# Scoring both softmax components side by side into three bank pairs, with the linear branch weighed by GpSimd

### Which function is being tuned?

```python
s = jnp.einsum('bqhcd,bkhcd->bhcqk', qi, k)      # two components c of 64 values
p = jax.nn.softmax(s, axis=-1)
a = p[:, :, 0] - lam * p[:, :, 1]
o = jnp.einsum('bhqk,bkhv->bqhv', a, v)
...
go = rmsnorm(go, gla_norm_w) * jax.nn.silu(gr)   # the linear branch, weighed in the same stage
```

### What does the change do?

A turn's two components are issued alternately (the long part of both, then the short part of both) and signalled once. The score units rotate through three bank pairs instead of two. The product with the values moves to the head of TensorE's loop iteration, ahead of the scores; the transposes keep the last place. Their buffer shrinks from two banks to one, and the meta columns go into the bank of the output, so the transposes also wait until the output before has been taken. VectorE takes both maxima ahead of the difference and takes the output one iteration earlier. The weighing of the linear branch moves from VectorE (16 pieces, 4 products) to GpSimd (12 operations on 512 columns, before it splits the next stage's first weights). ScalarE's order is untouched.

```diff
--- before.py
+++ after.py
@@ -990,19 +990,21 @@
         diffed, a_turned, aT_ready = s.sem("diffed"), s.sem("a_turned"), s.sem("aT_ready")
         o_done, o_taken = s.sem("o_done"), s.sem("o_taken")
         vec, own_squared = s.sem("vector_steps"), s.sem("own_squared")
+        root_ready, weighed = s.sem("root_ready"), s.sem("weighed")
         ident = const[:, CONSTS["ident"][0]:CONSTS["ident"][1]]
 
         turns = [(hd, t) for hd in range(DA_HEADS) for t in range(NT)]
 
         def pair(r, c):
 
-            return 2 * c
+            return 2 * ((2 * r + c) % 3)
 
         def scores_of(r, c):
             return bank[:, pair(r, c):pair(r, c) + 2, :].rearrange("p b n -> p (b n)")[:, 0:TM]
 
 
-        O_BANK, M_BANK, W_BANK = 4, 5, 6
+        O_BANK, W_BANK = 6, 7
+        meta_turned = bank[0:META, O_BANK, DA_V:DA_V + P]
         LINEAR_FROM = 4
         block = s.block()
 
@@ -1016,6 +1018,14 @@
         @block.gpsimd
         def _(pool):
             ring.open_raw(pool)
+            chain = Chain(pool, weighed)
+            pool.wait_ge(root_ready, 1)
+            for t in range(NT):
+                o = mix_g[:, t, :].rearrange("p (h v) -> p h v", h=GLA_HEADS)
+                scale = root[:, t * GLA_HEADS:(t + 1) * GLA_HEADS].unsqueeze(2)
+                chain(pool.tensor_tensor(o, o, scale.to_broadcast([P, GLA_HEADS, GLA_DV]), ALU.mult))
+                chain(pool.tensor_tensor(o, o, norm_w[:, :].unsqueeze(1).to_broadcast([P, GLA_HEADS, GLA_DV]), ALU.mult))
+                pool.tensor_tensor(mix_g[:, t, :], mix_g[:, t, :], gr[:, t, :], ALU.mult)
             for n in range(SLOTS - 1):
                 ring.take_lo(pool, n, n)
 
@@ -1041,8 +1051,8 @@
                     act.wait_ge(a_turned, e + 1)
                     if e >= 2:
                         act.wait_ge(o_done, e - 1)
-                    act.activation(aTm[:, e % 2, :], bank[0:META, M_BANK, 0:P], ACT.Copy)
-                    act.activation(aT[:, e % 2, :], bank[:, W_BANK + e % 2, :], ACT.Copy).then_inc(aT_ready, 1)
+                    act.activation(aTm[:, e % 2, :], meta_turned, ACT.Copy)
+                    act.activation(aT[:, e % 2, :], bank[:, W_BANK, :], ACT.Copy).then_inc(aT_ready, 1)
                 if r == 1:
                     act.wait_ge(mean, 1)
                     act.activation(root[:, :], ss[:, :], ACT.Sqrt).then_inc(rooted, 1)
@@ -1076,27 +1086,6 @@
             pe.wait_ge(q_ready, DA_HEADS)
             pe.wait_ge(k_ready, DA_HEADS + 1)
             for r in range(len(turns) + 3):
-                if r < len(turns):
-                    hd, t = turns[r]
-                    for c in range(2):
-                        u = 2 * r + c
-                        if r:
-                            pe.wait_ge(exped, u - 1)
-                        cc = slice(c * DA_DIM, (c + 1) * DA_DIM)
-                        b = pair(r, c)
-                        pe.matmul(bank[:, b, :], qT[cc, hd, t * P:(t + 1) * P], kT[cc, hd, 0:BANK],
-                                  start=True, stop=True)
-                        pe.matmul(bank[:, b + 1, 0:TM - BANK], qT[cc, hd, t * P:(t + 1) * P],
-                                  kT[cc, hd, BANK:TM], start=True, stop=True).then_inc(scored, 1)
-                if 2 <= r <= len(turns) + 1:
-                    e = r - 2
-                    pe.wait_ge(diffed, e + 1)
-                    pe.wait_ge(aT_ready, e)
-                    pe.transpose(bank[0:META, M_BANK, 0:P], a[:, e % 2, 0:META], ident)
-                    for kt in range(NT):
-                        last = pe.transpose(bank[:, W_BANK + e % 2, kt * P:(kt + 1) * P],
-                                            a[:, e % 2, META + kt * P:META + (kt + 1) * P], ident)
-                    last.then_inc(a_turned, 1)
                 if r >= 3:
                     e = r - 3
                     hd = turns[e][0]
@@ -1109,6 +1098,28 @@
                         last = pe.matmul(o, aT[:, e % 2, kt * P:(kt + 1) * P],
                                          v[:, kt, hd * DA_V:(hd + 1) * DA_V], start=False, stop=kt == NT - 1)
                     last.then_inc(o_done, 1)
+                if r < len(turns):
+                    hd, t = turns[r]
+                    if r:
+                        pe.wait_ge(exped, 2 * r - 1)
+                    for part in range(2):
+                        keys = slice(part * BANK, min((part + 1) * BANK, TM))
+                        for c in range(2):
+                            cc = slice(c * DA_DIM, (c + 1) * DA_DIM)
+                            last = pe.matmul(bank[:, pair(r, c) + part, 0:keys.stop - keys.start],
+                                             qT[cc, hd, t * P:(t + 1) * P], kT[cc, hd, keys], start=True, stop=True)
+                    last.then_inc(scored, 1)
+                if 2 <= r <= len(turns) + 1:
+                    e = r - 2
+                    pe.wait_ge(diffed, e + 1)
+                    pe.wait_ge(aT_ready, e)
+                    if e:
+                        pe.wait_ge(o_taken, e)
+                    pe.transpose(meta_turned, a[:, e % 2, 0:META], ident)
+                    for kt in range(NT):
+                        last = pe.transpose(bank[:, W_BANK, kt * P:(kt + 1) * P],
+                                            a[:, e % 2, META + kt * P:META + (kt + 1) * P], ident)
+                    last.then_inc(a_turned, 1)
 
         @block.vector
         def _(dve):
@@ -1128,16 +1139,6 @@
                 chain(dve.tensor_reduce(ss[:, :], sq[:, :, :], AX.X, ALU.add))
                 dve.tensor_scalar(ss[:, :], ss[:, :], 1.0 / GLA_DV, EPS, ALU.mult, ALU.add).then_inc(mean, 1)
 
-            def weigh_linear(r):
-
-                n, t = r, r // GLA_HEADS
-                o = mix_g[:, t, r % GLA_HEADS * GLA_DV:(r % GLA_HEADS + 1) * GLA_DV]
-                last = dve.scalar_tensor_tensor(o, o, root[:, n:n + 1], norm_w[:, :], ALU.mult, ALU.mult)
-                if r % GLA_HEADS == GLA_HEADS - 1:
-                    chain(last)
-                    dve.tensor_tensor(mix_g[:, t, :], mix_g[:, t, :], gr[:, t, :], ALU.mult)
-
-
             def take_output(e):
                 hd, t = turns[e]
                 dve.wait_ge(o_done, e + 1)
@@ -1146,17 +1147,18 @@
 
             def maximum(r, c):
                 u = 2 * r + c
-                dve.wait_ge(scored, u + 1)
+                dve.wait_ge(scored, r + 1)
                 if u >= 4:
                     dve.wait_ge(exped, u - 3)
                 dve.tensor_reduce(nmax[:, u % 4:u % 4 + 1], scores_of(r, c), AX.X, ALU.max, negate=True)\
                     .then_inc(maxed, 1)
 
             for r in range(len(turns) + 4):
-                if r >= 4:
-                    take_output(r - 4)
+                if 3 <= r < len(turns) + 3:
+                    take_output(r - 3)
                 if r < len(turns):
                     maximum(r, 0)
+                    maximum(r, 1)
                 if 1 <= r <= len(turns):
                     e = r - 1
                     o = 2 * (e % 2)
@@ -1168,15 +1170,11 @@
                     chain(dve.tensor_tensor(inv[:, o + 1:o + 2], inv[:, o + 1:o + 2], lam[:, 0:1], ALU.mult))
                     dve.scalar_tensor_tensor(a[:, e % 2, :], p[:, e % 2, 1, :], inv[:, o + 1:o + 2],
                                              a[:, e % 2, :], ALU.mult, ALU.add).then_inc(diffed, 1)
-                if r < len(turns):
-                    maximum(r, 1)
                 if r == 0:
                     norm_sums()
                 if r == LINEAR_FROM:
                     dve.wait_ge(rooted, 1)
-                    chain(dve.reciprocal(root[:, :], root[:, :]))
-                if LINEAR_FROM <= r:
-                    weigh_linear(r - LINEAR_FROM)
+                    dve.reciprocal(root[:, :], root[:, :]).then_inc(root_ready, 1)
 
 
 
```

### What does the profiler show before the change?

One profiled execution on the slowest core, in us unless ns is written; L12 is line 12 of the kernel. 1 busy time (PEld: TensorE's weight loads), 2 busy tenths in 40 slices (PEclk: granted clock), 3 DMA queues, 4 the chain that ended last, 5 costly groups with the idle time before them and its releaser, 6 DMA issues.

```text
span 2671.5 us, 33623 instructions
## 1 busy us (share of the span) xinstructions
PE 2598.5 (97%) x12573; PEld 2128.0 (80%) x12573; DVE 1542.6 (58%) x3293; ACT 933.0 (35%) x1470; POOL 1009.1 (38%) x615
## 2 busy tenths in 40 slices
PE   8999989999999999999999999999999999999998
PEld 7776678888888888888888888877977777788886
DVE  4235636999688522225888888844974445433322
ACT  4223533333344322223333333443234532422212
POOL 4320110389888888604777777110240000000000
PEclk9998799999999999999999999999999999999999
DMA  5210036845657666658999999832332123233321
GB/s 155 70 32 32 10 128 215 251 119 143 144 126 193 194 147 146 146 164 301 371 369 372 366 372 370 280 104 74 81 87 56 40 79 134 79 95 101 96 95 71
DMA packets 330945, 427.86 MB, mean 160 GB/s; under 512 B 58720, under 2 KB 246912, under 8 KB 330272
## 3 DMA queue, kind: packets, MB, share of 16 engines
q1 hardware_dynamic: 271392, 358.39, 41.5%
q0 software_dynamic: 59392, 67.34, 10.3%
HBM read 362.59 MB, written 63.05 MB: 159 GB/s over the span
## 4 chain that ended last, share of the span: by engine, by line
PE 79%; DVE 3%; ACT 2%; issue 1%; DVEq 0%; ACTq 0%
PE bank L208 25%; PE bank L211 25%; PE bank L212 25%; DVE s_wl L2539 1%; PE bank L1684 1%; PE bank L2477 1%; PE bank L1667 1%; ACT s_wh L2200 1%; PE bank L2452 0%; PE bank L2435 0%; PE bank L2475 0%; DVE s_score L2590 0%; ACT s_junk L374 0%; DVE s_best L2586 0%; ACT L2216 0%
## 5 line engine op out<-in xcount | busy, mean ns | idle before, releaser
L1723 DVE TENSOR_TENSOR pe_wl<-pe_raw,pe_wh 128x1024 fp32r<-128x1024 f32 x272 | 354.5, 1305 | 366.5 <-ACT pe_wh L1583 350.6
L1513 POOL DMA_INDIRECT scratch_sums<-pe_pick,pe_cell_u x256 | 429.9, 1679 | 78.1 <-issue 77.6
L208 PE MATMUL bank<-pe_xh,pe_wh 128*128 128x512 f32 x1152 | 453.2, 393 | 1.3 <-DVE pe_xl L451 1.3
L212 PE MATMUL bank<-pe_xh,pe_wl 128*128 128x512 f32 x1152 | 448.7, 389 | 0.0
L211 PE MATMUL bank<-pe_xl,pe_wh 128*128 128x512 f32 x1152 | 448.5, 389 | 0.0
L1583 ACT ACTIVATE pe_wh<-pe_raw 128x1024 fp32r<-128x1024 f32 x272 | 288.0, 1059 | 304.3 <-PE bank L212 269.1
L2539 DVE TENSOR_TENSOR s_wl<-s_raw,s_wh 128x1024 fp32r<-128x1024 f32 x143 | 192.9, 1351 | 278.8 <-ACT s_wh L2200 277.4
L208 PE MATMUL bank<-pe_wh,pe_hh 128*128 128x512 f32 x768 | 298.8, 389 | 0.0
L211 PE MATMUL bank<-pe_wl,pe_hh 128*128 128x512 f32 x768 | 298.8, 389 | 0.0
L212 PE MATMUL bank<-pe_wh,pe_hl 128*128 128x512 f32 x768 | 298.8, 389 | 0.0
L208 PEld LDWEIGHTS bank<-pe_xh,pe_wh 128*128 128x128 f32 x1152 | 216.4, 188 | 46.3 <-issue 1.2
(11 more groups left out here) (450 smaller groups left out, 4659.9 us busy)
## 6 DMA issues: line engine op xcount, KB each, us to landing
pe_raw<-in_peer_u SPq DMA_DIRECT2D x128, 512.0 KB
pe_raw<-in_peer_v SPq DMA_DIRECT2D x128, 512.0 KB
scratch_hidden<-pe_a_out SPq DMA_DIRECT2D x128, 256.0 KB
pe_a_in<-scratch_hidden SPq DMA_DIRECT2D x128, 192.0 KB
s_raw<-in_w_in SPq DMA_DIRECT2D x48, 512.0 KB, 3.8
s_raw<-in_w_gate_up SPq DMA_DIRECT2D x44, 512.0 KB, 4.0
scratch_sums<-pp_zeros SPq DMA_DIRECT2D x16, 1024.0 KB, 6.3
pe_added_gate<-scratch_sums SPq DMA_DIRECT2D x32, 512.0 KB
```

The source lines that it names most:

```text
L208: first = pe.matmul(out, lhs[0], rhs[0], start=start, stop=False, skip_group_check=skip)
L212: return pe.matmul(out, lhs[1], rhs[0], start=False, stop=stop, skip_group_check=skip)
L1513: pool.indirect_dma_start(cells, bass.IndirectOffsetOnAxis(ap=cell_u[:, t, at:at + 1], axis=0), pick[:, t, 2, at:at + 1], None, compute_op ...
L1723: dve.tensor_tensor(wl[:, i % RING, :], raw[:, i % RAW, :], wh[:, i % RING, :].bitcast(F32), ALU.subtract).then_inc(S["w_lo"], 1)
```

### What were the times without the change?

| what | before |
|---|---|
| median time, three runs | 2672.76 us (2666.61 to 2675.47) |
| the profiled execution's own time | 2673.47 us |
| its span | 2671.5 us |
| first exponential of the attention | starts at 240.9 us |
| last softmax difference (line 1169) | starts at 317.0 us |
| last product with the values | ends at 327.8 us |
| 240 to 260 us: PE, DVE, ACT busy, clock | 16.77, 12.07, 10.25 of 20 us, 0.57 |
| 300 to 318 us: PE, DVE, ACT busy, clock | 15.85, 14.88, 11.10 of 18 us, 0.99 |
| square of an output (line 1034), with its read-out | 0.30 + 0.19 us |
| read-out of an exponential's sum (line 1055) | 0.19 us |
| copy of the meta rows (line 1044) | 0.25 us, then line 1045 |
| product with the meta values (line 1107), at 270.76 us | 0.48 us for 2 instructions |
| product with the values (line 1109), at clock 0.50 | 2.08 us for 8 instructions |

### Faster or slower?

New time over old: 1.0154, so slower.

The changed kernel takes 2713.38 us (median of 4 runs, 2710.68 to 2716.72) against 2672.61 us for the kernel before in the same comparison: a ratio of 1.0154, with a 95% interval of 1.0136 to 1.0173. It is slower by 41 us. The profiled execution has a span of 2712.2 us, against 2671.5 us before.

The account below looks back on a forecast made before the run. The prediction took a one-turn loop, mostly at half clock, as the bound: 13 us, 87 to 125 and about 3 make 103 to 141 us instead of 76, about 48 lost when weighted; 2720 us, range 2692 to 2742.

Parts of the forecast that it names:

- The ring of one turn: Attention stage: ScalarE's copy, product, scores and exponentials wait for one another within one turn; before, the loop spanned two turns.
- The ring's length at full clock: Attention loop: square and copies 1.1, product 1.6, scores 1.6, maximum 0.7, exponentials 1.6, signals 0.15, about 6.7 us per turn.
- The exponentials with their read-outs: ScalarE's part of the loop: two exponentials with read-outs, put at 1.6 us per turn at full clock.
- three passes of four: TensorE's scores: one component's second pass overlaps the other's first, leaving three passes, about 1.6 us at full clock.
- a row of 2.02 us: Profile row before the change, from which the scores' 1.6 us at full clock was estimated.
- Mostly half clock: TensorE in the attention stage: idles over 2 us in each turn, so the clock was expected mostly at half.
- the 9.4 to 9.9 us per turn: Attention loop at half clock: product and scores double, giving about 9.4 to 9.9 us per turn.
- The thirteen turns: Attention turns with a product: thirteen were to take 87 to 125 us, before weight rounding.
- the 3 us put for these: Weight rounding on ScalarE in the attention stage, expected to add about 3 us.
- The first three turns: Start of the attention stage: three first turns need no product, some 13 us.
- 1 was put: Tail of the attention stage: expected to gain about 1 us.
- The relief of VectorE and the freed scores: Attention stage: VectorE loses some 0.6 us per turn; the third bank pair frees the scores from the second exponential.

### Why was the prediction right?

The main cause of the loss is the place of the product with the values in TensorE's loop. Moved ahead of the scores, it closes a ring of one turn: ScalarE's copy, product, scores, maxima, exponentials, and the next copy, which stands behind the second exponential in ScalarE's order. With this one order undone, and VectorE's output copy moved behind the maxima with it, the kernel took 2677.38 us, no different from before (ratio 0.9997, 0.9971 to 1.0024). With the order alone put into the kernel before, it took 2739.38 us. With nine spare products in each of TensorE's pauses, which kept the granted clock at 0.96 on the mean from 250 to 340 us, the changed kernel took 2689.93 us: some 16 of the 41 us are the length of the ring, the other 24 or so the lower clock.

The steps of the prediction, one by one:

- The ring of one turn was foreseen from the order of the loops, and it is what the trace shows: 43.1 us in which TensorE's weight load for the product waits for ScalarE's copy, in 16 of 16 turns.
- The ring's length at full clock was put at 6.7 us. With the gap in TensorE's work filled by spare products, and the clock at 1.00, it is 6.13 us. The exponentials with their read-outs took 1.37 us where 1.6 was put. The term that was mis-sized most is the scores: 1.6 us, as three passes of four, were expected, and they took 1.30 us from the first product's start to the maxima's start. The estimate came from a row of 2.02 us that was read as one at full clock. The granted clock from 268 to 270 us, where it lies, is 0.53. At clock 1.00 the kernel before needed 1.28 us for both components too, where no bank held the second one back:

```profile
294.48 1.14 PE L1087 MATMUL bank<-da_kT,da_qT 64*128 64x512 f32 x4
...
295.76 0.71 DVE L1152 TENSOR_REDUCE da_nmax<-bank 128x1 f32<-128x528 f32 x1 [0.89 <-PE bank L1089]
```

- "Mostly half clock" held, and the 9.4 to 9.9 us per turn put beside it did not. The changed kernel's turn from 311.31 to 319.73 us, with product and scores at half clock, took 8.42 us: product 2.72 and scores 2.37, where doubling had given 3.2 each. Against the full clock that is a factor of 1.8, and the full-clock terms had been put too high already. The ten turns without a weight rounding took 7.20 to 8.43 us, 7.90 on the mean, nearer to 8.42 than to the 6.13 of the full clock.
- The thirteen turns took 106.4 us with the weight roundings (251.66 to 358.03 us), where the forecast's terms gave 90 to 128. The three turns with a rounding were each about 1 us longer than their other steps make them, so the 3 us put for these were right.
- The first three turns took 11.4 us (240.3 to 251.7) where 13 were put. The last softmax difference starts 3.5 us behind the thirteen turns (361.55 us), because VectorE takes an output before it, and the sum had no term for this. From the last difference's end to the next stage's first copy it took 9.85 us in place of 12.68: 2.8 us gained where 1 was put.
- The relief of VectorE and the freed scores were rightly given no worth. VectorE waits 48.1 us for products and 27.7 us for scores in the stage, so time taken off it changes nothing: with the weighing put back on it the kernel took 2717.15 us, and the interval overlaps that of the change.

The time came out 41 us above before, where 47 had been forecast. The terms of the ring erred to the long side and the missing wait at the end to the short side, so part of the closeness is that errors cancelled.

### What carries over to other kernels?

When engines run fixed loops over software-pipelined turns, follow the ring of waits for each order of instructions and count how many turns it spans: a ring of one turn sets its whole sum as the period, however idle every engine is. Put work that waits for another engine's late step behind work whose inputs are ready, and check the engine at the far end too: by the order of the loops an early take of the output would close the same ring there, which no run tried by itself. Here the gap on TensorE cost twice, some 16 us as the wait and some 24 as the lower clock; filling it with spare products showed how much each of them was worth.

### What did the runs show of the hardware?

Two score products of 64 rows each, one on partitions 0 to 63 and one on 64 to 127, cost as much as one. At full clock both components, issued alternately, took 1.30 us from the first start to the maxima's start (300.57 to 301.87 us in the changed kernel with TensorE's pauses filled). In the kernel before, at clock 1.00, one component alone took 1.29 us (272.26 us to its maximum's start at 273.55). The alternate order is not what does it: the kernel before issues one component after the other, and both took 1.28 us there where the second had nothing to wait for (294.48 to 295.76 us). The Trainium skill, "TensorEngine Tiling (Array Packing)", section "Theoretical Speedup", gives up to twice the speed where the small dimension is 64 or less. The trace agrees: 1.30 us for two against 1.29 for one, for these float32 products, which appear as two instructions each.

VectorE's operations stretched beside GpSimd's. In the kernel after, GpSimd weighs from 267.5 to 282.8 us and splits weights after that. The timeline of VectorE there, and a turn later without GpSimd:

```profile
276.13 1.86 DVE L1171 SCALAR_TENSOR_TENSOR da_a<-da_p,da_inv,da_a 128x528 f32<-128x528 f32 x1
...
283.67 1.72 DVE L1169 TENSOR_SCALAR da_a<-da_p,da_inv 128x528 f32<-128x528 f32 x1
...
292.33 0.49 DVE L1169 TENSOR_SCALAR da_a<-da_p,da_inv 128x528 f32<-128x528 f32 x1
...
292.92 0.77 DVE L1171 SCALAR_TENSOR_TENSOR da_a<-da_p,da_inv,da_a 128x528 f32<-128x528 f32 x1
```

With the weighing back on VectorE, the same two operations never took more than 0.497 and 0.771 us. The Trainium skill, "SBUF — State Buffer", section "SBUF: two separate sides", says that a VectorE operation with two SBUF inputs and a GpSimd operation that reads SBUF take a shared pair of ports one after the other, each for its whole instruction. The trace agrees for the operation on line 1171, which reads da_p and da_a: 1.86 us against 0.77, with a GpSimd operation from 276.16 to 277.43 us inside it. The one on line 1169 reads da_p alone, beside its scalars, and was stretched as well (1.72 us against 0.49); why, these runs do not show. Here it cost little, because VectorE had time to wait: with the weighing back on it the kernel took 2717.15 us, no less than with it on GpSimd.
